# A third place for the cached pages of a pair of samples, and mask products at the end of the scores, in the sparse attention of a hybrid decoder step

### What is the reference?

```python
def mla_attend(q_lat, q_r, q_pos, ckv, kr):
    ...
        s = (jnp.einsum('bthc,bsc->bhts', ql, ckv).astype(jnp.float32)
             + jnp.einsum('bthr,bsr->bhts', qr, kr).astype(jnp.float32)) * scale
        ...
        p = jax.nn.softmax(jnp.where(causal[None, None], s, -jnp.inf), axis=-1).astype(ckv.dtype)
        return jnp.einsum('bhts,bsc->bthc', p, ckv)

def dsa_attend(q, iq, iw, q_pos, ik, topk, fetch_kv):
    ...
        score = jnp.einsum('bth,bths->bts', iwb.astype(jnp.float32), jax.nn.relu(dots))
        _, idx = lax.top_k(jnp.where(causal[None], score, -jnp.inf), topk)
        kv = fetch_kv(idx)
        kg, vg = kv[:, :, :, 0], kv[:, :, :, 1]
        s = jnp.einsum('btgnd,btkgd->btgnk', qg, kg).astype(jnp.float32) * DSA_HEAD_DIM ** -0.5
        p = jax.nn.softmax(...)
        return jnp.einsum('btgnk,btkgd->btgnd', p, vg)

# in reference(), after both
h_s = h_s + mixer_output(o_lat, o_dsa, w_uv[l], w_o[l])
h_s = h_s + cross_attend(rms_norm(h_s, norm_mem[l]), cache_mem_k[l], cache_mem_v[l], wq_x[l], wo_x[l])
h_s = h_s + peer(rms_norm(h_s, norm_ffn[l]), ...)
```

### What does the change do?

A turn's place comes from a list, `SLOT`, instead of alternating. Turns 0 to 5 keep their places. Turn 6 gets a third place, made of the region of `krT` (the cached MLA rotary keys, free after the scores of turn 3) and of the halves of `w_o` used for the prompt (free after the eighth `wo_mm`). Turn 7 gets the place of turn 4 instead of that of turn 5. ScalarE issues its share of the pages of turn 7 during turn 4, and its share of turn 6 after turn 3. The full `w_o` is loaded where place 0 lay, after turn 5 instead of after turn 6, and weights that come later are swapped accordingly. In the DSA scores the mask products of all five banks now follow the products with the keys, and the wait for the mask moves there too.

```diff
-        w_o = region(8192, KD, D)
+        w_o = region(0, KD, D)
...
-        wqx = region(0, KD, 256)
-        wkv = region(2048, KD, 512)
-        memr = region(6144, 2, D)
+        wqx = region(8192, KD, 256)
+        wkv = region(10240, KD, 512)
+        memr = region(14336, 2, D)
...
+        SLOT = [1, 0, 1, 0, 1, 0, 2, 1]
+
+        def page(i, b2, j):
+
+            if SLOT[i] < 2:
+                return KV[:, SLOT[i], b2, j, :]
+            if b2 == 0:
+                return region(16384 + 256 * j, 256)
+            return region(34440 + 256 * j, 256) if j < 8 else kT[:, (j - 8) // 2, 256 * (j % 2):256 * (j % 2) + 256]
+
+        def user_before(i):
+
+            return next((u for u in range(i - 1, -1, -1) if SLOT[u] == SLOT[i]), None)
...
         def load_kv(eng, i, pages, done):
 
             kind, p = SMP[i]
+            user = user_before(i)
             if i == 0:
                 eng.wait_ge(S["at_oe"], n_self)
                 eng.wait_ge(S["out_st"], 16 * 4 * NBLK)
             elif i == 1:
                 eng.wait_ge(S["xi_mm"], 20)
+            elif SLOT[i] == 2:
+                eng.wait_ge(S["ss_S"], NB // 2)
+                eng.wait_ge(S["wo_mm"], len(WO))
             for n, (b2, j) in enumerate(pages):
-                if i >= 2 and (n == 0 or j // 4 != pages[n - 1][1] // 4):
-                    eng.wait_ge(S["ss_c"], 5 * (i - 2) + j // 4 + 1)
-                load_page(eng, KV[:, (i + 1) % 2, b2, j, :], ("poolM", "poolD")[kind], 2 * p + b2, j,
-                          done[(i + 1) % 2])
+                if user is not None and (n == 0 or j // 4 != pages[n - 1][1] // 4):
+                    eng.wait_ge(S["ss_c"], 5 * user + j // 4 + 1)
+                load_page(eng, page(i, b2, j), ("poolM", "poolD")[kind], 2 * p + b2, j, done[SLOT[i]])
...
-            sp.wait_ge(S["ss_c"], 5 * (NB - 1))
+            sp.wait_ge(S["ss_c"], 5 * (max(i for i in range(NB) if SLOT[i] == 0) + 1))
             sp.dma_start(w_o, T["w_o"]).then_inc(S["wo_in"], 16)
...
-                    if c >= 1 and i + 2 >= NB // 2 and i + 2 < NB:
-
-                        load_kv(act, i + 2, [x for x in ACT_PAGES if x[1] // 4 == c - 1], kv_act)
+                    n = {2: 4, 3: 5, 4: 7}.get(i)
+                    if c >= 1 and n:
+                        load_kv(act, n, [x for x in ACT_PAGES if x[1] // 4 == c - 1], kv_act)
+                if i == 3:
+                    load_kv(act, 6, ACT_PAGES, kv_act)
...
             def pair_scores(i):
...
-                if kind == 1:
-                    pe.wait_ge(S["mbs_done"], 1)
...
-                    else:
+                if kind == 1:
+                    pe.wait_ge(S["mbs_done"], 1)
+                    for kc in range(5):
+                        n = 512 if kc < 4 else NS
                         a, c = divmod(min(kc, 3) * 512, PART)
```

More of the change, by code:

```diff
@@ L197, in block_a @@
         kr_in = [sem(f"kr_in{i}") for i in range(4)]
-        kv_sp = [sem(f"kv_sp{i}") for i in range(2)]
-        kv_pool = [sem(f"kv_pool{i}") for i in range(2)]
-        kv_act = [sem(f"kv_act{i}") for i in range(2)]
+        kv_sp = [sem(f"kv_sp{i}") for i in range(3)]
+        kv_pool = [sem(f"kv_pool{i}") for i in range(3)]
+        kv_act = [sem(f"kv_act{i}") for i in range(3)]
         SMP = [(kind, p) for kind in range(2) for p in range(NB // 2)]
+        SLOT = [1, 0, 1, 0, 1, 0, 2, 1]
[7 more added lines that the diff above has]
+            return next((u for u in range(i - 1, -1, -1) if SLOT[u] == SLOT[i]), None)
         IK_SP = 9
@@ L225, in load_index_keys, with loads_before, queue_pages @@
                     load_page(eng, ikT[64 * b2:64 * b2 + 64, p, j * PAGE:(j + 1) * PAGE], "ikT", b, j, done)
+        def loads_before(i, queue):
+            return 16 * sum(len(queue_pages(u, queue)) for u in range(i + 1) if SLOT[u] == SLOT[i])
+        def queue_pages(i, queue):
+            if SMP[i][0] == 0:
+                return PAGES if queue == "sp" else []
+            return {"sp": SP_PAGES, "pool": POOL_PAGES, "act": ACT_PAGES}[queue]
         def load_kv(eng, i, pages, done):
             kind, p = SMP[i]
+            user = user_before(i)
             if i == 0:
@@ L1177, in pair_scores @@
                 kind, p = SMP[i]
-                slot = (i + 1) % 2
-                pe.wait_ge(kv_sp[slot], 16 * (len(PAGES) * min(i // 2 + 1, 2) + len(SP_PAGES) * max(i // 2 - 1, 0)))
+                slot = SLOT[i]
+                pe.wait_ge(kv_sp[slot], loads_before(i, "sp"))
                 if kind == 0:
@@ L1183, in pair_scores @@
                 else:
-                    pe.wait_ge(kv_pool[slot], 16 * len(POOL_PAGES) * (i // 2 - 1))
-                    pe.wait_ge(kv_act[slot], 16 * len(ACT_PAGES) * (i // 2 - 1))
+                    pe.wait_ge(kv_pool[slot], loads_before(i, "pool"))
+                    pe.wait_ge(kv_act[slot], loads_before(i, "act"))
                 if i >= 1:
@@ L1203, in pair_scores @@
                             if kc < 4:
-                                k = KV[:, slot, b2, 4 * kc + a, 0:128]
+                                k = page(i, b2, 4 * kc + a)[:, 0:128]
                             else:
@@ L1249, in pair_values @@
                         for a in range(4):
-                            v = KV[:, (i + 1) % 2, b2, 4 * c + a, 128:256]
+                            v = page(i, b2, 4 * c + a)[:, 128:256]
                             last = M(out, v, PTs[:, k % 2, a * P + 64 * b2:a * P + 64 * b2 + 64],
```

### What did one profiled run look like?

How to read it: one execution, slowest core, us unless ns; L and a number is a source line. 1 busy time by engine, 2 the same in 40 slices (tenths; PEclk the granted TensorE clock), 3 DMA queues, 4 the chain that set the end, 5 groups by cost and what they waited for, 6 DMA issues and landing times.

```text
span 2439.2 us, 37526 instructions
## 1 busy us (share of the span) xinstructions
PE 2232.2 (92%) x12808; PEld 1809.7 (74%) x12808; DVE 1606.9 (66%) x3389; ACT 882.3 (36%) x1407; POOL 1041.5 (43%) x968
## 2 busy tenths in 40 slices
PE   6988789899778969969999995999999999999998
PEld 3534445366674549969999995888888888888886
DVE  1333986187112336888899982688878888888775
ACT  2115234122122222245555562343334333343343
POOL 1001003442110012207877725787878777773221
PEclk9988679899878669989999997999999999999999
DMA  5000001545434024148888877499998989999983
GB/s 194 10 9 18 1 4 49 155 138 166 132 139 164 1 90 163 44 147 231 221 227 241 235 239 263 161 327 357 341 357 319 342 323 349 330 327 332 327 281 116
DMA packets 240121, 479.95 MB, mean 197 GB/s; under 512 B 49249, under 2 KB 141794, under 8 KB 238562
## 3 DMA queue, kind: packets, MB, share of 16 engines
q1 hardware_dynamic: 161666, 314.60, 38.2%
q0 software_dynamic: 71680, 144.69, 18.3%
q10 hardware_dynamic: 6624, 18.88, 2.2%
HBM read 436.26 MB, written 41.80 MB: 196 GB/s over the span
## 4 chain that ended last, share of the span: by engine, by line
PE 51%; DVE 3%; DMA 2%; ACT 1%; issue 0%; POOL 0%; SPq 0%; POOLq 0%; ACTq 0%
PE psC L2216 30%; PE psC L2233 19%; PE psC L2204 2%; DMA rU<-in_peer_uT 1%; DVE Ul L2042 1%; ACT Uh L1962 0%; DVE gi L1392 0%; DMA gates<-gst 0%; DVE ohC L2058 0%; DVE gv L1389 0%; DVE cand L1396 0%; DVE wide L1455 0%; DVE ohI L2055 0%; SPq L1850 0%; POOL stD L1949 0%
## 5 line engine op out<-in xcount | busy, mean ns | idle before, releaser
L2216 PE MATMUL psC<-xh,Uh 128*128 128x256 f32 (+1 forms) x2048 | 611.5, 299 | 44.8 <-DVE Ul L2042 42.9
L2216 PE MATMUL psC<-xl,Uh 128*128 128x256 f32 (+1 forms) x2048 | 605.9, 296 | 0.0
L2216 PE MATMUL psC<-xh,Ul 128*128 128x256 f32 (+1 forms) x2048 | 605.4, 296 | 0.0
L2216 PEld LDWEIGHTS psC<-xh,Uh 128*128 128x128 f32 x2048 | 387.4, 189 | 57.8 <-issue 25.5
L1911 POOL DMA_INDIRECT ring<-in_peer_v,idxV x256 | 293.8, 1148 | 246.9 <-DVE h L2099 133.8
L2216 PEld LDWEIGHTS psC<-xh,Ul 128*128 128x128 f32 x2048 | 387.9, 189 | 5.8
L2216 PEld LDWEIGHTS psC<-xl,Uh 128*128 128x128 f32 x2048 | 387.3, 189 | 0.0
L2042 DVE TENSOR_TENSOR Ul<-rU,Uh 128x1024 fp32r<-128x1024 f32 x256 | 312.2, 1221 | 89.8 <-ACT Uh L1962 88.6
L1919 POOL DMA_INDIRECT aS<-acts,idxA x256 | 313.7, 1225 | 79.6 <-issue 77.7
L2099 DVE SCALAR_TENSOR_TENSOR h<-ring,wS,h 128x1024 f32<-128x1024 f32 x256 | 327.7, 1287 | 10.4 <-DMA ring<-in_peer_v,idxV 10.1
L1962 ACT ACTIVATE Uh<-rU 128x1024 fp32r<-128x1024 f32 x256 | 270.0, 1055 | 131.1 <-DMA rU<-in_peer_uT 128.2
(11 more groups left out here) (305 smaller groups left out, 3341.7 us busy)
## 6 DMA issues: line engine op xcount, KB each, us to landing
rU<-in_peer_uT SPq DMA_DIRECT2D x256, 512.0 KB, 5.1
rV<-in_peer_v SPq DMA_DIRECT2D x128, 512.0 KB, 5.4
gr<-gates SPq DMA_DIRECT2D x32, 640.0 KB, 7.6
arena<-in_poolM SPq DMA_DIRECT2D x128, 128.0 KB, 2.1
acts<-stage SPq DMA_DIRECT2D x32, 512.0 KB, 5.3
gates<-gst ACTq DMA_DIRECT2D x6, 2048.0 KB, 8.5
wraw<-in_w_pq SPq DMA_DIRECT2D x16, 512.0 KB, 3.5
gates<-zeros SPq DMA_DIRECT2D x4, 2048.0 KB, 8.8
```

The costliest lines, as they stand in the source:

```text
L2216: last = M(bank(6 + k, hi - lo), a[:, at, c], x[:, d, lo:hi], start=(d == 0 and a is Uh and x is xh), stop=(d == KD - 1 and x is xl))
```

### What were the times without the change?

| | before |
|---|---|
| time, median of 3 | 2436.02 us (2435.57 to 2438.84) |
| time of the profiled execution | 2440.92 us |
| its span | 2439.2 us |
| mean granted TensorE clock | 0.927 of full speed |
| PE busy | 2232.2 us (92%) |
| DVE busy | 1606.9 us (66%) |
| POOL busy | 1041.5 us (43%) |
| ACT busy | 882.3 us (36%) |

### What did the forecast say?

With nothing filling TensorE between steps, each DSA turn was taken as a chain: scores, maximum, exponential, transposes with values. Turn 6's 5.6 us grew to 17.7 us by turn 7's scores' end, other parts nothing: 2418.5 us, 2409 to 2426.

### What happened to the run time?

Faster: a run takes 1.1% less time than it did.

The changed kernel takes 2410.66 us (median; 2409.12 to 2411.71) against 2436.97 us for the kernel before in the same comparison. The ratio is 0.9891, with a 95% interval of 0.9876 to 0.9906: 26.3 us, or 1.1%, less. Its profiled execution has a span of 2407.4 us. TensorE is busy for 2211.2 us of it at a mean granted clock of 0.933. The difference of the two profiled spans, 31.8 us, is larger than that of the medians: 4.8 us of it had already come about when turn 4's scores began (613.11 us against 617.88), ahead of everything that is changed.

A forecast was written before the change was run, and what follows sets the result against it.

The forecast's parts named there:

- main term: Ahead of the scores of turns 6 and 7: TensorE's waits for pages, 8.80 and 8.67 us, should both go.
- The chain behind the waits: The previous turn's exponential releases the scores of turns 6 and 7: 5.6 us at turn 6, 17.7 us in all.
- The clock as part of the gain: Turn 7's scores start without idle time and at full clock, taking 8.0 us instead of 10.1.
- The last turn at half clock: Turn 7's transposes drop to half clock after a stop of 2.3 us and stay there, as before.
- the extra 8 us: Turn 7's transposes: should they keep full clock, some 8 us more are gained.
- The rival by which the time would have ended at 2441 us: Clock stays 0.5 through turns 5 and 6, each some 8 us longer, scores some 6; chance of slower 0.03.
- grouping the mask products give nothing: DSA scores: grouping the mask products gains nothing, as they are not waited for.
- Loading w_o earlier: The earlier load of w_o gains nothing, as it is not waited for.

### Why was the prediction right in its main term and wrong in one step?

The main cause of the gain is that TensorE no longer waits for cached pages ahead of the scores of turns 6 and 7, the last two of eight turns that each attend for a pair of samples. Before, it stood still for 8.80 and 8.67 us there. With the third place alone, and the mask products in their old order, the kernel took 2416.87 us against 2437.67 us, and the stretch from turn 4's scores to the end of turn 7 shrank from 114.2 to 95.5 us, by 18.7 us. Nearly all the rest of the measured 26.3 us comes from the order of the mask products: with both parts the stretch is 88.9 us, 6.6 us less again. The shares depend on the order in which the parts are taken: the mask order alone shrinks the stretch by 12.6 us, and the third place on top of it by 12.8 us (101.6 to 88.9).

The prediction expected 2418.5 us, within 2409 to 2426, all of it from the place. The third place alone came out at 2416.87 us, close to that. The 2410.66 us of the whole change is also within those bounds, near their fast end, but only together with a gain that the prediction had put at nothing.

**The chain behind the waits.** The prediction said that with the pages there early, the exponential of the turn before would release each turn's scores, and that this is worth 5.6 us at turn 6 and 17.7 us by the end of turn 7's scores. That was right in kind and close in size. With the place alone turn 6 starts 5.9 us earlier against turn 5 (24.27 us behind it instead of 30.13), and then turn 7 against turn 6 by 10.3 us (19.43 instead of 29.71). From the start of turn 4's scores to the end of turn 7's it is 18.3 us less. The lines of PE show the released turn: `[8.80 <-DMA arena<-in_poolD]` has become `[3.60 <-ACT arena L559]` for turn 6, and turn 7 has only `[0.24 <-ACT arena L559]` left.

**The clock as part of the gain.** The prediction expected turn 7's scores at full clock, as no stop stands ahead of them: 8.0 instead of 10.1 us. With the place alone they took 7.8 us. Before the change, the granted clock was 0.51 while TensorE stood still (682 to 691 us), and the first 16 products behind took 2.85 us; the same 16 took 1.55 us, with the place alone, behind a stop of only 0.24 us. Closing a wait gave back more than the wait: 2.4 us of scores on top. At turn 6, where a stop of 3.60 us is left, the first 16 still take 2.85 us.

**The last turn at half clock.** The prediction expected turn 7's chunks to fall to half clock again behind their stop of 2.33 us. They did: the clock was 0.61 over 683 to 688 us, and the 16 value products took 3.67 us, where those of turn 6 took 2.00 us or less. So the extra 8 us that the prediction held possible, should the clock stay full, is not what brought the time down to 2410.66 us. The rival by which the time would have ended at 2441 us, turns 5 and 6 at half clock, didn't happen.

**The step that failed: "grouping the mask products give nothing".** The prediction reasoned that nothing waits for the mask, and so put this term of its sum at nothing. Nothing does wait for it, but TensorE's own scores stand on the chain, and they became shorter. The term is worth 6.6 us of the stretch beside the place and 12.6 us alone. A DSA turn's scores took 7.8 us at full clock with a mask product between the banks and take 5.2 us with all five behind. In turn 4, 1.7 us of the 2.6 lie in the key products and 0.8 us in the mask products. Moving the masks alone, with two places as before, made the kernel 13.5 us faster (2424.18 against 2437.67 us). The key products of the two samples of a pair fill one half of the array's columns each (128 rows by 64 columns), and TensorE runs the end of one group together with the start of the next. Single starts from the records show it, in the changed kernel:

```
one half alone:  613.275 613.384 613.493 613.602            (109 ns apart)
two halves:      613.768 613.820 613.877 613.930 613.986    (about 55 ns apart)
next group:      starts at 613.608, 614.101, 614.595, 615.088, ... (0.49 us apart; a group is 8 records)
```

With a mask product behind each bank, only the two groups of one bank overlapped, and banks started 1.83 us apart; with the masks last they start 0.99 us apart. It isn't the width of the mask product alone: mask products cut to 64 columns between the groups made it worse, 11.6 us for a turn's scores. Neither the number type nor the length of the product is needed to explain it. That was shown with float32 products of 512 columns behind each group of keys in the MLA turns: where these had 128 rows like the keys, a bank took 1.73 us, and where they had 64 rows, 4.03 us. The bank took 2.57 us in either kind of turn with one full-width product behind both groups, and its key products 1.51 us from start to start, as with a mask product behind them: a product over all 128 columns keeps the banks apart too, also at 128 rows. The Trainium skill, "TensorEngine Tiling (Array Packing)", section "Key Properties", says that changing the tiling mode drains the engine, and that different tiles can compute in parallel. By that rule each mask product costs a drain on its way in and one on its way out; these measurements agree with it, and with a price beside the lost overlap. Eight key records 0.109 us apart would take 0.87 us, but between the float32 products of 64 rows the next product started 1.02 us behind the first of them, so the change in and the change out came to 0.15 us together. The five masks at the end cost 0.64 us together, against four times 0.32 and once 0.20 us between the banks; standing together, four of them start in pairs 7 ns apart (617.702 and 617.709, 617.928 and 617.935).

**What the two parts cost each other.** Alone they gain 18.7 and 12.6 us over the stretch, together 25.4 and not 31.3. Some 3 us of the difference lie between the starts of turns 4 and 5. Turn 4's scores end 2.6 us earlier, but ScalarE is then issuing ten pages in one go, two for turn 5 and eight for turn 6 (613.31 to 624.11 us), and the maximum that it waits for was ready at 620.92 us. So turn 5 starts 13.36 us behind turn 4, although the scores are shorter, where with the mask order alone it starts 10.10 us behind. Moving turn 6's pages from ScalarE to SyncE's queue brought that to 10.11 us and took 2.1 us off the stretch. The prediction had not named this delay. The rest of the difference lies in the scores of turns 6 and 7. Without the third place these began behind the page waits, and the mask order shortened them by 3.2 and 3.3 us; beside it, by 1.4 and 2.6 us. At turn 6 the clock has part in that: its scores ran at a granted clock of 0.84 with the place alone and of 0.64 with both parts. Why the clock rose later there is not shown.

**Loading w_o earlier.** The prediction gave it nothing, and the traces agree, though no run has it alone: the load is issued at 665.72 us instead of 710.77, and its first product waits in both kernels for VectorE only, 2.10 us.

### What carries over to other kernels?

Where a double buffer is refilled only as its last user frees it, look at the stage in which no other work fills the engine: a third place for the last turns takes no more memory if another tensor is dead by then. It gives back the wait and, where no other stop is left in its place, the low clock behind it. Before calling a reordering of matmuls free because nobody waits for them, look at their shapes: in this kernel it paid to let the products of one shape that fill half the array stand together, with those of another row or column count behind all of them. And an engine that both computes and issues loads should not be given its loads just before its next step on the chain.

### What did the hardware show that was not expected?

- A change between 128 and 64 rows is enough to end the overlap of two column halves, with nothing else changed: 4.03 against 1.73 us for a bank. Streaming the rotary keys twice, once for each half, was faster than once in full width (1.73 against 2.57 us), since the halves ran together. A whole kernel with that cut in all MLA turns was slower, 2426.11 us, because in two of its four turns the halves had 64 rows.
- With groups of eight records on alternate halves, each group overlaps both of its neighbours: a new group starts every 0.49 us, where eight records alone take 0.87 us. Two halves that were never idle would give 0.44 us a group, an estimate (half of 0.87). Read by their spacing of 0.109 us, the starts also say that a group's first product (613.608 us) begins ahead of the last three records of the group before it (613.711, 613.820 and 613.930 us), which stand earlier in the program.
- ScalarE needed 10.80 us to issue ten pages in one go. The starts of the issues were 1.07 to 1.09 us apart, but for two gaps of 1.5 and 1.4 us. The issues of two pages stand 1.08 us apart as well (637.06 and 638.14 us), which makes the 1.43 us of a pair. The issue itself takes 0.37 us of it; the rest is ScalarE's own work, reading the page's number above all (0.28 us). From 618 to 622.5 us the DMA engines were 96% busy, and from 636.9 to 639 us 38%, with the same spacing in both, so the delay comes from the number of pages, and not from the load of the DMA engines.
